# Moving the adaptive-modulation reductions of a two-block fp32 transformer kernel to earlier stages

### What is the reference?

```python
def second_block(x, c, ctx, c_ctx, w_mod, b_mod, ...):
    s_c = jax.nn.silu(c)
    s_ctx = jax.nn.silu(c_ctx)[None]
    for i in range(2):
        mod = (s_c @ w_mod[i] + b_mod[i])[:, None, :]            # 1024 -> 6 * 1024
        sh1, sc1, gt1, sh2, sc2, gt2 = jnp.split(mod, 6, axis=-1)
        mod_c = (s_ctx @ w_mod[i][:, :n_mod_c] + b_mod[i][:n_mod_c])[:, None, :]
        mc = jnp.split(mod_c, n_mod_c // D_MODEL, axis=-1)
        h = modulate(rms_norm_2(x, g_norm1[i]), sh1, sc1)         # shift and scale: the first third
        hc = modulate(rms_norm_2(ctx, g_norm1[i]), mc[0], mc[1])
        p, pc = h @ w_in[i], hc @ w_in[i]
        ...                                                       # three attention-like branches
        mix = merge_branches(y_na, y_gm, y_mla, gates, na_w_o[i], gm_w_o[i], mla_w_o[i], w_out[i])
        x_new = x + gt1 * mix                                     # the rest is first read here
        x_new = x_new + gt2 * squared_relu_mlp(modulate(rms_norm_2(x_new, g_norm2[i]), sh2, sc2), ...)
```

### What was edited?

All 48 slices of layer 0 are taken through `LC` in one go, from the first norm on, and the gating constants are loaded into `LC` behind the last of them. Of the 96 steps 40 are in the first block (new: two after `sk`, one after every tile of merge A in place of every second, six after `Aout`; gone: the eight after `pleg`). The other 56 go into the projections of layer 0: two after each `k`, `q` and `cq` tile, three after `ckv` and `kr`, four after each `gv` and `v` tile. Merge B0 has none, and the second load and silu of the rows are gone. The bias and the gains of the later 32 slices are added ahead of the wait for the gating constants.

```diff
-            gp.wait_ge(tile_ready, plan.tile_at["sq3"] + 1)
-            for n in range(MOD_EARLY):
+            gp.wait_ge(tile_ready, plan.tile_at["n_mix"] + 1)
+            for n in range(MOD_TILES):
                 load_mod(0, n)
-            gp.wait_ge(mod_used, MOD_EARLY)
+            gp.wait_ge(mod_used, MOD_TILES)
             gp.dma_start(LC[:, :], t["lc"][0]).then_inc(lc_loaded, 16)
-            gp.wait_ge(ml_done, 2 * MLA_H)
-            for st in range(2):
-                gp.dma_start(SCM[st], t["c_rows"][:, st * D:st * D + D]).then_inc(c_between, 16)
-            gp.wait_ge(tile_ready, plan.tile_at["B0mix3"] + 1)
-            for n in range(MOD_EARLY, MOD_TILES):
-                load_mod(0, n)
...
                         if L == "B0" and b:
-                            for _ in range(3):
-                                modulate_next(0)
...
-                        if L == "B0" and hf:
-                            for j in range(4):
-                                split(f"{L}gate{b}{hf}{j}")
-                                for _ in range(3 if b else 4):
-                                    modulate_next(0)
...
-                            if L == "A" and j % 2:
+                            if L == "A":
                                 modulate_next(0)
...
             for j in range(SWA_KV):
                 split(f"sk{j}")
+                modulate_next(0)
...
                 dve.nop().then_inc(x_ready, 1)
+                if j < KD - 2:
+                    modulate_next(0)
...
                 if j >= 4:
                     add_square(j - 3, 2 * S, NS)
-                modulate_next(0)
...
                     for j in range(n):
                         split(f"{L}{name}{j}")
+                        if l == 0 and name != "u":
+                            for _ in range(3 if name in ("ckv", "kr") else 2):
+                                modulate_next(0)
...
                     split(f"{L}gv{q_}")
+                    if l == 0:
+                        for _ in range(4):
+                            modulate_next(0)
                     dve.wait_ge(freed["act"], plan.freed[f"{L}gv{q_}"][1])
...
                 for j in range(4):
                     split(f"{L}v{j}")
+                    if l == 0:
+                        for _ in range(4):
+                            modulate_next(0)
+                if l == 0:
+                    assert c["mod"][0] == len(steps[0])
+                    dve.wait_ge(mod_step, c["mod"][0])
+                    modulation_bias(0, 2 * KD, MOD_TILES)
+                    gains(0, 1)
                 dve.wait_ge(lc_loaded, 16 * (l + 1))
```

More of the change, by code:

```diff
@@ L78 @@
 MOD_TILES = 6 * KD
-MOD_EARLY = 2 * KD
 HALF = 64
@@ L390, in program @@
         BELOW = RT[:, 680:936].rearrange("p (j e) -> p j e", j=2 * OVER)
-        SCM = [x[:, :, :].rearrange("p a n -> p (a n)") for x in (SQ, R)]
         MW = LC[:, :].rearrange("p (b n) -> p b n", b=2)
@@ L440, in program @@
                                                    sem("mod_step"))
-        c_between, silu_between = sem("c_loaded_between"), sem("silu_c_between")
         mw_landed = [sem(f"w_mod_landed{i}") for i in range(2)]
@@ L676, in load_mod @@
                 i = MOD_TILES * l + n
-                if n >= 2 and (l, n - 2) not in ((0, MOD_EARLY - 2), (0, MOD_EARLY - 1)):
+                if n >= 2:
                     gp.wait_ge(mod_used, i - 1)
                 gp.dma_start((MW, MW2)[l][:, n % 2, :], t["w_mod"][i]).then_inc(mw_landed[n % 2], 16)
-            gp.wait_ge(tile_ready, plan.tile_at["sq3"] + 1)
-            for n in range(MOD_EARLY):
+            gp.wait_ge(tile_ready, plan.tile_at["n_mix"] + 1)
+            for n in range(MOD_TILES):
                 load_mod(0, n)
-            gp.wait_ge(mod_used, MOD_EARLY)
+            gp.wait_ge(mod_used, MOD_TILES)
             gp.dma_start(LC[:, :], t["lc"][0]).then_inc(lc_loaded, 16)
-            gp.wait_ge(ml_done, 2 * MLA_H)
-            for st in range(2):
-                gp.dma_start(SCM[st], t["c_rows"][:, st * D:st * D + D]).then_inc(c_between, 16)
-            gp.wait_ge(tile_ready, plan.tile_at["B0mix3"] + 1)
-            for n in range(MOD_EARLY, MOD_TILES):
-                load_mod(0, n)
             gp.wait_ge(tile_ready, plan.tile_at["B0out7"] + 1)
             gp.dma_start(BR[:, 2 * D:4 * D], t["c_rows"]).then_inc(c_again, 16)
-            gp.wait_ge(mod_used, MOD_TILES)
             gp.dma_start(LC[:, :], t["lc"][1]).then_inc(lc_loaded, 16)
@@ L1333, in merge @@
                     for hf in range(2):
[L1334 to L1337, removed]
                         for j in range(4):
@@ L1545, in _ @@
                 merge(L, [b["YN"], b["U"], b["YM"]], b["Y"], T)
-                if l == 0:
-                    act.wait_ge(mod_used, MOD_TILES)
                 norm(f"{L}n2", KD, lambda k: X[:, k, 0:T], lambda k: NS2[:, k, 0:T], T, 1.0 / D,
@@ L1723, in merge @@
                                           ).then_inc(branch_split, 1)
-                        if L == "B0" and b:
-                            for _ in range(3):
-                                modulate_next(0)
                     for hf in range(2):
-                        if L == "B0" and hf:
-                            for j in range(4):
-                                split(f"{L}gate{b}{hf}{j}")
-                                for _ in range(3 if b else 4):
-                                    modulate_next(0)
                         for j in range(4):
@@ L1894, in modulate_next @@
                 n, st = steps[l][c["mod"][l]]
-                early = l == 0 and n < MOD_EARLY
                 c["mod"][l] += 1
                 done = sum(c["mod"])
-                if st == 0 and n == 0:
+                if c["mod"][l] == 1:
                     dve.wait_ge((silu_c, silu_again)[l], 1)
-                if l == 0 and st == 0 and n == MOD_EARLY:
-                    dve.wait_ge(silu_between, 2)
                 if done > 1:
@@ L1905, in modulate_next @@
                     dve.wait_ge(mw_landed[n % 2], 16 * (MOD_TILES // 2 * l + n // 2 + 1))
-                dve.tensor_tensor_reduce(out=JUNK[:, :], in0=(MW, MW2)[l][:, n % 2, :], in1=SC2[:, st, :] if l else SC[:, st, :] if early else SCM[st], scale=1.0,
+                dve.tensor_tensor_reduce(out=JUNK[:, :], in0=(MW, MW2)[l][:, n % 2, :], in1=(SC, SC2)[l][:, st, :], scale=1.0,
                                          scalar=0.0, op0=ALU.mult, op1=ALU.add,
@@ L2052, in gains @@
                                                   in1=VEC[:, at:at + KD], op0=ALU.add, op1=ALU.mult))
-            assert c["mod"][0] == 2 * MOD_EARLY
+            assert c["mod"][0] >= 4 * KD
             dve.wait_ge(mod_step, c["mod"][0])
@@ L2171, in _ @@
                 merge(L, [b["YN"], b["U"], b["YM"]], b["Y"], T)
[L2172 to L2176, removed]
                 for j in range(KD):
```

### What does the profiler show before the change?

How to read it: one execution, slowest core, us unless ns; L and a number is a source line. 1 busy time by engine, 2 the same in 40 slices (tenths; PEclk the granted TensorE clock), 3 DMA queues, 4 the chain that set the end, 5 groups by cost and what they waited for, 6 DMA issues and landing times.

```text
span 2179.2 us, 29267 instructions
## 1 busy us (share of the span) xinstructions
PE 2053.5 (94%) x11412; PEld 1582.4 (73%) x11412; DVE 1244.1 (57%) x2204; ACT 934.7 (43%) x1604; POOL 54.3 (2%) x106
## 2 busy tenths in 40 slices
PE   7989889999969999999999999999989898999999
PEld 7859735455466775457887788888877654999999
DVE  3657642333364334764888576666664366566665
ACT  4454322221265454664323353323246566445553
POOL 0000000000000000000100000000000000000000
PEclk8989889999989998999999999999999999999999
DMA  8616379999743310012665444455543100654554
GB/s 287 203 51 211 122 306 409 409 409 409 283 127 124 97 46 1 20 59 78 217 194 169 135 136 145 144 179 196 189 153 117 46 20 22 187 180 136 189 180 136
DMA packets 210683, 366.01 MB, mean 168 GB/s; under 512 B 7795, under 2 KB 152691, under 8 KB 209651
## 3 DMA queue, kind: packets, MB, share of 16 engines
q1 hardware_dynamic: 195858, 307.52, 40.9%
q0 software_dynamic: 14688, 56.63, 7.9%
HBM read 363.08 MB, written 1.05 MB: 167 GB/s over the span
## 4 chain that ended last, share of the span: by engine, by line
PE 86%; DVE 8%; ACT 4%; issue 1%; DMA 1%; DVEq 0%; SPq 0%; ACTq 0%
PE PS L747 19%; PE PS L748 19%; PE PS L749 19%; PE PS L1032 6%; PE PS L1058 3%; PE PS L853 3%; PE PS L869 2%; PE PS L1069 2%; PE PS L1014 2%; PE PS L881 2%; DVE CR L1605 1%; ACT CR L1239 1%; PE PS L1169 1%; PE PS L859 1%; DVE JUNK L1906 1%
## 5 line engine op out<-in xcount | busy, mean ns | idle before, releaser
L1605 DVE TENSOR_TENSOR CR<-ring,CR 128x1024 fp32r<-128x1024 f32 x328 | 399.9, 1222 | 359.4 <-ACT CR L1239 349.5
L747 PE MATMUL PS<-HH,CR 128*128 128x256 f32 (+1 forms) x1488 | 505.8, 340 | 35.5 <-DVE HL L1654 15.8
L748 PE MATMUL PS<-HL,CR 128*128 128x256 f32 (+1 forms) x1488 | 495.6, 333 | 0.0
L749 PE MATMUL PS<-HH,CR 128*128 128x256 f32 (+1 forms) x1488 | 495.1, 333 | 0.0
L1239 ACT ACTIVATE CR<-ring 128x1024 fp32r<-128x1024 f32 x328 | 344.0, 1051 | 268.2 <-PE PS L749 266.9
L747 PEld LDWEIGHTS PS<-HH,CR 128*128 128x128 f32 x1488 | 290.4, 195 | 70.5 <-issue 44.7
L747 PE MATMUL PS<-AR,CR 128*128 128x256 f32 (+1 forms) x960 | 319.1, 332 | 8.9 <-DVE AR L1714 8.9
L748 PE MATMUL PS<-AR,CR 128*128 128x256 f32 (+1 forms) x960 | 318.2, 331 | 0.0
L749 PE MATMUL PS<-AR,CR 128*128 128x256 f32 (+1 forms) x960 | 317.9, 331 | 0.0
L748 PEld LDWEIGHTS PS<-HL,CR 128*128 128x128 f32 x1488 | 290.4, 195 | 29.3 <-issue 4.6
L749 PEld LDWEIGHTS PS<-HH,CR 128*128 128x128 f32 x1488 | 289.8, 195 | 25.5
(11 more groups left out here) (247 smaller groups left out, 2623.8 us busy)
## 6 DMA issues: line engine op xcount, KB each, us to landing
ring<-in_w_in SPq DMA_DIRECT2D x66, 1024.0 KB, 5.4
ring<-in_ffn_w SPq DMA_DIRECT2D x64, 1024.0 KB, 5.4
ring<-in_w_exp SPq DMA_DIRECT2D x30, 1024.0 KB, 12.6
SCR<-in_w_exp SPq DMA_DIRECT2D x30, 1024.0 KB, 13.1
LC<-in_w_mod POOLq DMA_DIRECT2D x48, 512.0 KB, 4.5
BR<-in_w_mod POOLq DMA_DIRECT2D x48, 512.0 KB, 3.9
HHF<-in_w_exp SPq DMA_DIRECT2D x18, 1024.0 KB, 13.1
HLF<-in_w_exp SPq DMA_DIRECT2D x18, 1024.0 KB, 14.2
```

The costliest lines, as they stand in the source:

```text
L747: pe.matmul(bank, wh, xh, start=start, stop=False)
L748: pe.matmul(bank, wh, xl, start=False, stop=False)
L749: return pe.matmul(bank, wl, xh, start=False, stop=stop)
L1605: dve.tensor_tensor(lo, src, hi, ALU.subtract).then_inc(lo_done, 1)
```

### What were the times without the change?

| what | value |
|---|---|
| time, median of 3 | 2173.11 us (2172.78 to 2180.96) |
| profiled execution | 2180.96 us, its span 2179.2 us |
| TensorE busy | 2053.5 us (94%) |
| VectorE busy | 1244.1 us (57%) |
| ScalarE busy | 934.7 us (43%) |
| one modulation step on VectorE | 1.22 us, and 0.08 us for its sum |
| one weight split on VectorE (128 x 1024) | 1.22 us |
| load of 1 MB of gating constants into `LC`, issue to landing | 5.0 us |
| load of one 512 KB slice of `w_mod` into `LC`, issue to landing | 4.5 us |
| 611 to 645 us (`pleg`): TensorE / VectorE busy | 29.37 / 27.19 of 34 us |
| 735 to 757 us (`B0gv`): TensorE / VectorE busy | 21.12 / 6.18 of 22 us |
| 757 to 781 us (`B0v`): TensorE / VectorE busy | 23.11 / 7.10 of 24 us |
| 1032 to 1186 us (merge B0): TensorE / VectorE busy | 154.00 / 134.45 of 154 us |

### What did the forecast say?

The prediction took TensorE to bound the kernel. From 2173 us it took 7 for `pleg`, added 4 for merge A and `Aout` and 23 for the projections: 2193, with some overlap 2190 us, range 2176 to 2204.

### What happened to the run time?

New time over old: 1.0121, so slower.

| | before | after |
|---|---|---|
| time, median | 2173.05 us (2172.78 to 2180.96) | 2201.67 us (2199.40 to 2202.90) |
| ratio to before | | 1.0121, 95% interval 1.0097 to 1.0146 |
| profiled execution, its span | 2180.96, 2179.2 us | 2208.33, 2206.5 us |
| TensorE / VectorE busy | 2053.5 / 1244.1 us | 2058.1 / 1244.1 us |

The kernel became 28.6 us slower. Both profiled executions lie 7 to 8 us above their medians and have the same granted clock of 0.80 from 29 to 49 us, so their difference of 27.3 us can be read stage by stage.

The account below looks back on a forecast made before the run.

Parts of the forecast that it names:

- merge B0 gives nothing for its 64 steps: In merge B0: it loses 64 steps but keeps TensorE busy for all of its 154 us, so nothing saved.
- `pleg` gives 7 us, all from TensorE's wait for VectorE's squares: At the end of `pleg`: without its eight steps, most of TensorE's 9.3 us wait for squares goes; 7 us gained.
- merge A and `Aout` lose 4 us, by late merged parts: In merge A and `Aout`: steps in the last output tiles delay the merged parts `Aout` reads; 4 us lost.
- a split of `v` stands behind sixteen steps and moves to about 781, for 8 us lost: In `v`: the fourth weight chunk's split moves from 759.60 to about 781, wanted at about 774; 8 us lost.
- the gating load and the last split of `u` behind it cost another 10 us, and 5 us more fall ahead of the mixing products: In `u`: its last split waits behind the gating load, about 10 us lost; some 5 us ahead of the mixing products.
- some overlap would bring 2193 down to 2190 us: Over the whole kernel: the summed terms give 2193 us, and some overlap lowers the forecast to 2190 us.

### Why was the prediction right on the direction, and where its terms were off?

The time went from 2173 to 2202 us. **The main cause:** thirty modulation steps, with the loads of their slices, were put after the `gv` and `v` tiles of layer 0, ahead of weight splits, the load of the gating constants and the gating norm in VectorE's program. Sixteen of them ran as one block without a split, and the other fourteen as a second one. TensorE then stood 12.80 us for the third weight chunk of `v` and 13.86 us for the third chunk of `u`. With these steps and loads left out the kernel took 2172.0 us, 29.7 us less, and both waits were gone.

The steps of the prediction are judged below by TensorE's lag, the time by which a matmul starts later than the same matmul of the kernel before.

- **That merge B0 gives nothing for its 64 steps** (TensorE was busy for all of its 154 us): right. The lag was 30.5 us at 1001 us and at 1186 us. It fell by 1 us at the first matmuls of merge B0 and by 2.6 us just behind it, which the prediction had not counted.
- **That `pleg` gives 7 us, all from TensorE's wait for VectorE's squares:** the mechanism was right, but only part of the gain. That wait fell from 9.3 to 4.5 us, so by 4.8 us and not by 7. A wait of 4.2 us for a weight split in the middle of the stage, which the prediction did not count, fell to 0.4, and the lag fell by 10.6 us in all. With this part of the change alone the kernel took 2164.3 us, 9.3 us less than before.
- **That merge A and `Aout` lose 4 us, by late merged parts:** the lag grew by 7.9 us in merge A behind its first matmuls. TensorE's waits for splits there rose from 3.1 to 6.3 us and those for merged parts from 3.9 to 5.8; the prediction had named only the merged parts. With the doubled steps taken out of merge A, and six left in `Aout`, this lag did not grow.
- **That a split of `v` stands behind sixteen steps and moves to about 781, for 8 us lost:** it moved to 781.15, but it was the third chunk of `v` and not the fourth, so TensorE wanted it one chunk (5.44 us) earlier. The wait was 12.8 us. This is the step that was mis-sized most. That 781 came out so exactly is partly luck: the prediction took four splits out of a stretch that held three, and so gave the steps 22 us in place of 23.2, and it let them start at 755.65, where they started at 754.48.
- **That the gating load and the last split of `u` behind it cost another 10 us, and 5 us more fall ahead of the mixing products:** it was the third split of `u`, and the wait was 13.9 us. There were fourteen steps after `v` and not sixteen, but the first came only at 793.34 (VectorE waited 7.58 us for ScalarE's copy of a chunk, which waited for the late TensorE to free a buffer) and the steps waited 5 us for loads. Behind that wait the lag grew by only 2 us more. The stage lost 32 us where 23 were counted; some 5 of them lie behind the two waits, where the granted clock was lower.
- **That some overlap would bring 2193 down to 2190 us:** there was none. The late `v` made VectorE late again, which made TensorE late again.

So the direction and the place of the loss were right, but that the time, 2202 us, fell in the predicted range of 2176 to 2204, near its upper end, is partly luck: the losses in merge A and in the projections were counted 4 and 9 us too small, the gains in `pleg` and around merge B0 each some 4 us too small.

Arithmetic and loads are two paces of the same chain. With the arithmetic of the thirty steps left out the time fell by 16 us; with their loads left out by 10; with both by 30. With the same work but three splits put ahead of steps it fell by 7 us: the waits of 12.8 and 13.9 us went, 1.3 and 1.7 us came at neighbouring splits and 19.7 us for the split of the last `u` chunk, behind the gating load and the gating norm. These differences of medians also carry what differed between executions elsewhere, such as the clock early in the kernel; in the projections alone the lag grew by 14, 7, 33 and 4 us less. So position decides which split TensorE waits for, but most of the loss stays: the sixteen steps take 24 us where TensorE gives the four `gv` or `v` tiles 22 to 24 us together. The Trainium skill, on the page "PSUM — Partial Sum Buffer", section "Engine vs sequencer instructions", says that VectorE's queue is strict FIFO. The trace agrees: the splits that TensorE waits for start at 781.15, behind the last step of `gv` (778.95) and its statistics.

One step on 1024 elements takes 1.22 us, as long as a weight split of the same size. The Trainium skill, "VectorE: DVE Perf Modes", in its section on the TRN2 errata, gives (N+151)/0.96 ns for an fp32 `tensor_tensor` add. By it, 1224 ns is an estimate for N = 1024, carried over from the add to the step; the trace agrees, as the median of the steps is 1224 ns.

Open: how much of the wait in `u` is the load of the gating constants by itself. VectorE waits 4.56 us for it, which is a third of the 13.9 us, but no run loaded them elsewhere.

### What carries over to other kernels?

When filler work is moved in an in-order engine's program, look at what stands behind its new place, and how much filler stands ahead of it in one block. Here 64 steps beside a busy TensorE were free and 30 others cost 30 us. Weight splits stood behind both; but in merge B0 only three or four steps stood between two splits, and after `gv` sixteen ran ahead of the next one. Idle share is not room: VectorE was busy for 6 of 22 us in `gv`, but it could start the steps only near the end of that stretch, as all splits of `gv` stand ahead of them, and the next split was wanted before they could end. Of a change with several parts, try them singly: the part that relieved `pleg` made the kernel 0.4% faster, and was buried under the rest.

### What did the runs show of the hardware?

After 12.8 us of idle TensorE the granted clock was 0.76 of full speed from 781 to 797 us, against 1.00 in the undisturbed `v`, and the lag grew by another 2.7 us. With the arithmetic left out, sixteen steps on eight slices of 512 KB, loaded through two buffers by GpSimd once a buffer was free, still took 18.7 us; VectorE waited for loads in 13.8 of them.
